# Hybrid Conformer/DeltaNet trunk with a top-2 mixture of experts: new order of the routing, of the first expert pair and of the end, and four scatter banks

## The edit

**Routing.** The router weights get 64 columns per chunk (of which 36 count), and even and odd chunks go to PSUM partitions 0 to 63 and 64 to 127; a matmul with the constant `fold` adds the two and turns the logits. ScalarE normalises the tile (four instructions per tile) in place of VectorE. `route` is cut into `choose`, `exponents` and `weights`, with fewer instructions. The last chunks of the output projection, the router's steps and the ranks and selection of tile 0 are interleaved. The first gather runs in two halves, tile 0 while tile 1 is still being routed, on four banks; the totals for the number of rounds come behind it, and the wait for them (`plan_ready`) moves behind the first half of expert 1's gate/up.

**First pair.** `down` of expert 0 stands between the two halves of expert 1's gate/up, and `load_a` of expert 3 ahead of `load_b` of expert 2.

**Every pair.** `turn_hidden` reads 64 partitions and writes 64 columns per piece; it comes behind `turn_weights`. The scatter uses four banks (2, 7, 5, 6), takes the columns that VectorE copied first (`column`), and waits for ScalarE's copy only at its third piece.

**End.** The last down matrix goes to the buffer `half_a[0]`, its load waits for `a_free`. The spreading of the final gains stands in the last pair. The last `down` runs column half by column half, so that VectorE copies the first while the second runs. VectorE scales tile 0 between the last adds, and eight stores of 256 KB go out.

```diff
+GATHER_FIRST = (5, 6, 4, 7)
+SCATTER_BANKS, LAST_SCATTER_BANKS = (2, 7, 5, 6), (2, 7)
...
+        def column(i):
+            c = (0, 2, 1, 3)[i % 4]
+            return slice(BANK * c, BANK * (c + 1))
...
+            def load_last_d(u):
+                sp.wait_ge(a_free, u + 1)
+                for i in (1, 0):
+                    sp.dma_start(half_a[0][i], down_v[NE - 1, i]).then_inc(d_full[1][i], 16)
...
             def last_pair_of(u):
                 load_b(NE - 2, 1, u)
                 load_d(NE - 2, 0, u)
-                load_d(NE - 2, 1, u)
+                load_last_d(u)
...
             load_a(0, 2, 0, 0)
             load_b(0, 1, 0)
+            load_a(0, 3, 0, 1)
             load_b(0, 2, 0)
             load_d(0, 1, 0)
-            load_a(0, 3, 0, 1)
...
+            def router_product(t, g):
...
+                for k in range(4):
+                    n, side = 4 * g + k, CAP * (k % 2)
+                    last = mm(banks[2][side:side + CAP, P * t:P * (t + 1)], w_rt[:, 36 * n:36 * n + CAP], uTf[g % 2][:, k, :],
+                              start=n < 2, stop=n >= KD - 2)
...
+            last_chunks(0, SLOTS, KD)
+            last_chunks(1, SLOTS, KD)
+            router_turn(1, 0)
+            pe.wait_ge(route_dve, 1)
+            mm(ranks[:, 0:NE], supper, oh1[:, 0, :], start=True, stop=True)
+            mm(ranks[:, NE:2 * NE], ones, oh1[:, 0, :], start=True, stop=False).then_inc(ranks_done, 1)
...
+            first_gather(0, 0)
+            first_gather(0, 1)
+            first_gather(0, 2)
             pe.wait_ge(route_dve, TT)
...
+            mm(ranks[:, NE:2 * NE], supper, oh1[:, 1, :], start=False, stop=True).then_inc(ranks_done, 1)
+            first_gather(0, 3)
+            pe.wait_ge(un_ready, 8)
+            pe.wait_ge(sel_ready, 1)
+            for g in range(4):
+                first_gather(1, g).then_inc(gather_done, 1)
...
             def turn_hidden(u):
-                pe.wait_ge(hid_ready, u + 1)
                 for f in range(KF):
-                    last = tr(banks[2][:, P * f:P * (f + 1)], hid_f[:, f, :], ident)
+                    last = tr(banks[2][:, CAP * f:CAP * (f + 1)], hid_f[CAP:P, f, :], ident[CAP:P, CAP:P])
                 last.then_inc(hid_turned, 1)
...
+            def last_down(p):
...
+                for q in range(2):
+                    for n_f, f in enumerate((2, 3, 0, 1)):
...
+                        last = down_part(half_a[0], 1, n_f, f, q)
+                    last.then_inc((last_down_half, down_done)[q], 1)
...
+            def scatter(p, sb=SCATTER_BANKS):
                 pe.wait_ge(selw_ready, p + 1)
-                pe.wait_ge(y_act, 2 * p + 2)
                 pe.wait_ge(y_dve, 2 * p + 2)
                 for i in range(8):
-                    if i >= 2:
-                        pe.wait_ge(scatter_read, 8 * p + i - 1)
-                    mm(banks[7 if i % 2 else 2], sel_wT[:, P * (i // 4):P * (i // 4 + 1)],
-                       ypair[:, BANK * (i % 4):BANK * (i % 4 + 1)], start=True, stop=True).then_inc(scatter_done, 1)
+                    if i == 2:
+                        pe.wait_ge(y_act, 2 * p + 2)
+                    if i >= len(sb):
+                        pe.wait_ge(scatter_read, 8 * p + i - len(sb) + 1)
+                    mm(banks[sb[i % len(sb)]], sel_wT[:, P * (i // 4):P * (i // 4 + 1)],
+                       ypair[:, column(i)], start=True, stop=True).then_inc(scatter_done, 1)
...
+                def between():
+                    turns(p)
+                    if last_pair:
+                        for k4, bank in enumerate((5, 6, 0)):
+                            final_norm_rows(bank, k4)
+                    if first_pair:
...
+                        down(p, 0)
+                gate_up(p, 1, None if first_pair else lambda: scatter(p - 1), between)
...
                 if last_pair:
                     turn_hidden(2 * p + 1)
+                    final_norm_rows(1, 3).then_inc(fin_turned, 1)
+                    last_down(p)
...
+            for i in range(8):
+                dve.wait_ge(scatter_done, first_added + i)
+                add_block(i, LAST_SCATTER_BANKS)
+                if i == 5:
+                    dve.wait_ge(fin_act, 1)
+                    dve.wait_ge(fin_turned, 1)
+                    scaled(0, 0)
+                elif i > 5:
+                    scaled(0, i - 5)
+            scaled(0, 3)
+            dve.wait_ge(fin_act, 2)
+            for q in range(4):
+                scaled(1, q)
```

More of the change, by code:

```diff
@@ L256, in hybrid_kernel @@
         baT = region_s[0:16, 0:T]
-        lgT = rows[0:36, 0:SEQ]
+        lgT = rows[:, 0:SEQ]
+        fold = cst[:, C_FOLD:C_FOLD + 36]
+        logits_tok = [banks[2][:, SEQ + 36 * t:SEQ + 36 * (t + 1)] for t in range(TT)]
+        ranks = banks[3][:, 0:3 * NE]
         ln_sq = [region_u[:, 2 * SEQ * i:2 * SEQ * (i + 1)].rearrange("p (c n) -> p c n", c=2) for i in range(4)]
@@ L557, in _ @@
                 with sp.Fori(1, rounds) as r:
[L558 removed]
+                    load_a(0, 0, r * NE, 0, True)
                     load_b(0, 0, r * NE)
@@ L846, in _ @@
                 pass
-            second_router = router(1)
-            for q in range(4):
-                for _ in project_out(1, range(SLOTS, KD), [q]):
-                    pass
-                for _ in range((0, 1, 2, 2)[q]):
-                    next(second_router)
-            for _ in second_router:
-                pass
-            pe.wait_ge(route_dve, TT)
-            ranks = banks[3][:, 128:128 + 3 * NE]
-            mm(ranks[:, 0:NE], supper, oh1[:, 0, :], start=True, stop=True)
@@ L860, in _, with last_chunks @@
-            mm(ranks[:, NE:2 * NE], supper, oh1[:, 1, :], start=True, stop=False)
-            mm(ranks[:, NE:2 * NE], ones, oh1[:, 0, :], start=False, stop=True)
+            def last_chunks(q, first, end):
+                for _ in project_out(1, range(first, end), [q]):
+                    pass
+            last_chunks(0, SLOTS, KD)
[3 more added lines that the diff above has]
+            mm(ranks[:, 0:NE], supper, oh1[:, 0, :], start=True, stop=True)
@@ L935, in down @@
                     if n_f % 2 == 0:
[L936 removed]
+                        pe.wait_ge(d_full[x_][f // 2], 16 * (p + 1))
                     for q in range(2):
[L938 to L941 removed]
+                        if hid_before_end is not None and n_f == KF - 1 and q == 1:
+                            pe.wait_ge(hid_ready, hid_before_end + 1)
@@ L992, in _ @@
                     one_round(r)
-            pe.wait_ge(fin_loaded, 16)
-            for k in range(KD):
-                c0 = P * (k % 4)
-                last = mm(banks[(0, 1, 5, 6)[k // 4]][:, c0:c0 + P], ident[0:KD, k:k + 1].to_broadcast([KD, P]), fin_rows,
-                          start=True, stop=True)
-            last.then_inc(fin_turned, 1)
         @block.scalar
@@ L1603, in _, with rank @@
-            dve.memset(hid[:, :], 0.0)
-            dve.wait_ge(route_dve, TT)
-            dve.wait_ge(ranks_done, 1)
-            step(stt(out=rank3[:, :, 0:NE], in0=banks[3][:, 128:128 + 2 * NE].rearrange("p (t n) -> p t n", t=TT), scalar=1.0,
-                     in1=oh1[:, :, :], op0=ALU.add, op1=ALU.mult))
-            step(ts(rank3[:, :, 0:NE], rank3[:, :, 0:NE], -1.0, None, ALU.add))
+            def rank(t):
+                dve.wait_ge(ranks_done, t + 1)
+                step(stt(out=rank3[:, t, 0:NE], in0=ranks[:, NE * t:NE * (t + 1)], scalar=1.0, in1=oh1[:, t, :],
+                         op0=ALU.add, op1=ALU.mult))
+                step(ts(rank3[:, t, 0:NE], rank3[:, t, 0:NE], -1.0, None, ALU.add))
@@ new lines, in _ @@
+            dve.wait_ge(h_loaded, 16)
+            for q in range(4):
+                add_out(0, q)
+            for g in range(4):
+                take_turned(0, g)
+            choose(0)
+            exponents(0)
+            weights(0)
+            add_out(1, 0)
+            add_out(1, 1)
+            take_turned(1, 0)
+            rank(0)
+            select_weights(0, 0)
+            select_gather(0, 0).then_inc(sel_first, 1)
+            add_out(1, 2)
+            take_turned(1, 1)
+            take_turned(1, 2)
@@ L1611, in plan @@
+            add_out(1, 3)
+            take_turned(1, 3)
+            choose(1)
+            exponents(1)
+            rank(1)
+            select_gather(1, 0).then_inc(sel_ready, 1)
+            weights(1)
+            select_weights(1, 0).then_inc(selw_first, 1)
             def plan():
-                step(dve.tensor_reduce(cmx, banks[3][:, 128 + 2 * NE:128 + 3 * NE], AX, ALU.max))
+                dve.wait_ge(totals_done, 1)
+                step(dve.tensor_reduce(cmx, ranks[:, 2 * NE:], AX, ALU.max))
```

306 lines of the change are left out of this document (181 added, 125 removed).

## The computation

```python
glog = t @ w_group + b_group;  gsel = argmax(glog);  p_group = softmax(glog)[gsel]
elog = (t @ w_router + b_router).reshape(-1, 4, 8)[gsel]
top_v, top_i = top_k(elog, 2);  w_k = softmax(top_v) * p_group
comb = scatter of w_k to 32 experts
hid = silu(t @ w_gate[e]) * (t @ w_up[e]) * comb[:, e]
out = out + hid @ w_down[e]          # over all 32 experts
h = rmsnorm(h + out, final_norm)
```

## Baseline

| | us |
|---|---|
| median of three runs | 1646.74 |
| the profiled execution | 1647.11 |
| its span | 1645.1 |
| TensorE matmul busy | 1579.6 |
| VectorE busy | 556.8 |
| ScalarE busy | 236.2 |

### One profiled run, no edit

The page is one execution under the profiler, slowest core; times in us unless marked ns, Lnnn a source line. Parts: engine busy times, 40 slices in busy tenths (PEclk is TensorE's granted clock), DMA queues, the critical chain, the costliest instruction groups (busy, mean ns, idle before and its releaser), DMA issues.

```text
span 1645.1 us, 18763 instructions
## 1 busy us (share of the span) xinstructions
PE 1579.6 (96%) x7669; PEld 876.0 (53%) x7669; DVE 556.8 (34%) x1123; ACT 236.2 (14%) x464; POOL 51.8 (3%) x54
## 2 busy tenths in 40 slices
PE   8999999999989999889999999999999999999995
PEld 6878778777877444433444344344334434434432
DVE  2666243436778313312213212221221321222122
ACT  2024333321110201001000000000100000000012
POOL 0000020202020000000000000000000000000000
PEclk9999999999999999899999999999999999999997
DMA  9632233213223226579999999999999999999963
GB/s 353 208 143 105 103 103 103 67 36 103 103 103 139 117 102 237 215 314 421 427 428 427 430 429 427 428 428 430 428 428 428 430 429 427 428 429 429 428 290 127
DMA packets 64369, 478.40 MB, mean 291 GB/s; under 512 B 11281, under 2 KB 11826, under 8 KB 37170
## 3 DMA queue, kind: packets, MB, share of 16 engines
q1 hardware_dynamic: 64032, 477.52, 70.7%
q10 hardware_dynamic: 290, 0.23, 0.0%
HBM read 475.63 MB, written 2.10 MB: 290 GB/s over the span
## 4 chain that ended last, share of the span: by engine, by line
PE 77%; DMA 15%; DVE 5%; issue 1%; ACT 1%; SPq 1%; POOL 0%; ACTq 0%; DVEq 0%
PE bank L909 20%; PE bank L648 19%; DMA ring<-in_w_up_dram 14%; PE bank L940 10%; PE bank L954 7%; PE bank L777 6%; PE bank L878 4%; PE bank L708 1%; PE bank L715 1%; PE bank L717 1%; PE bank L924 1%; DVE region_m L1444 1%; DMA region_qy<-in_w_down_dram 0%; PE bank L611 0%; DVE region_m L1475 0%
## 5 line engine op out<-in xcount | busy, mean ns | idle before, releaser
L909 PE MATMUL bank<-ring,region_m 128*64 128x512 f32 x2048 | 457.5, 597 | 8.7 <-DMA ring<-in_w_up_dram 8.2
L648 PE MATMUL bank<-region_u,ring 128*128 128x272 f32 (+1 forms) x1536 | 368.7, 393 | 0.0
L648 PEld LDWEIGHTS bank<-region_u,ring 128*128 128x128 f32 x1536 | 285.1, 191 | 51.8 <-issue 0.9
L909 PEld LDWEIGHTS bank<-ring,region_m 128*64 128x64 f32 x2048 | 141.3, 137 | 287.1 <-issue 266.8
L940 PE MATMUL bank<-region_qy,region_s 128*64 128x512 f32 x1024 | 228.0, 598 | 7.0 <-DMA region_qy<-in_w_down_dram 7.0
L940 PEld LDWEIGHTS bank<-region_qy,region_s 128*64 128x64 f32 x1024 | 74.4, 138 | 154.7 <-issue 154.7
L1647 DVE TENSOR_TENSOR region_s<-region_s,bank 64x512 f32<-64x512 f32 x32 | 22.1, 691 | 344.7 <-ACT region_s L1202 344.7
L878 PEld LDWEIGHTS bank<-region_m,region_u 128*128 128x128 f32 x1024 | 117.0, 194 | 14.6 <-issue 12.2
L954 PE MATMUL bank<-region_m 128*128 128x512 f32 x256 | 123.2, 618 | 1.6 <-DVE region_m L1654 1.6
L878 PE MATMUL bank<-region_m,region_u 128*128 128x128 f32 x1024 | 120.0, 279 | 2.3 <-DVE region_m L1632 2.3
L1662 DVE TENSOR_TENSOR region_h<-region_h,bank 128x512 f32<-128x512 f32 x128 | 88.0, 688 | 79.1 <-PE bank L954 79.1
(11 more groups left out here) (253 smaller groups left out, 955.3 us busy)
## 6 DMA issues: line engine op xcount, KB each, us to landing
ring<-in_w_gate_dram SPq DMA_DIRECT2D x64, 2048.0 KB, 11.7
ring<-in_w_up_dram SPq DMA_DIRECT2D x64, 2048.0 KB, 16.1
region_qy<-in_w_down_dram SPq DMA_DIRECT2D x64, 2048.0 KB, 14.6
ring<-in_w_in_dram SPq DMA_DIRECT2D x48, 1024.0 KB, 6.9
ring<-in_w_out_dram SPq DMA_DIRECT2D x12, 1024.0 KB, 4.9
region_qy<-in_w_out_dram SPq DMA_DIRECT2D x4, 1024.0 KB, 11.8
region_qy<-in_x_dram SPq DMA_DIRECT2D x2, 1024.0 KB, 7.5
region_h<-in_x_dram SPq DMA_DIRECT2D x1, 2048.0 KB, 9.5
```

The source lines that it names most:

```text
L648: last = mm(banks[n % 2][:, 0:width], slot[s][:, 512 * k + P * j:512 * k + P * (j + 1)], uT[:, 4 * g + k, T - width:T], start=g == k == 0, ...
L909: last = mm(banks[x_][CAP * v:CAP * (v + 1), :], uTe[:, 4 * g + k, CAP * x_:CAP * (x_ + 1)], w_gu[v][:, k0:k0 + 512], start=g == k == 0, s ...
```

## Measured

The edit saved 2.2% of the run time.

The changed kernel takes 1611.03 us (median of four runs, 1610.18 to 1612.16) against 1646.82 us before (four runs, 1645.59 to 1648.32): ratio 0.9783, 95% interval 0.9766 to 0.98. The profiled execution has a span of 1608.4 us; before it was 1645.1, so the difference to be explained is 36.7 us. The forecast was 1611.

The account below looks back on a forecast made before the run. The prediction took the load stream, its start, hole and tail, to bound the kernel. Routing 9.5, hole 8.5 and end 17.5 sum to 35.5 us less: median about 1611 us, forecast 1603 to 1614 (60%), wider range 1603 to 1622.

Parts of the forecast that it names:

- What bounds the kernel: Expert loop: its end is set by when the load stream becomes continuous and how many loads remain; 58.74 us per pair.
- Routing: From the last output-projection matmul to the first gate/up: 9.5 us less, bounds 5.5 and 13.
- Net 0.3 more: Routing: about 2.3 us of added TensorE work ahead of the last projection matmul, less savings of 0.7 and 1.25.
- The hole: Load stream behind expert 1's second half: 10.8 us standstill closes, a later one of 2.3 remains; 8.5 us less.
- The 1.7 us that the prediction kept without an explanation: First gate/up to landing of expert 31's first half, kernel before: reckoned 891.6 us, trace 893.3; the difference was kept.
- Every pair: nothing: Loop: four scatter banks (0.75 us) and 64-partition turns (perhaps 0.4) shorten TensorE's pair, but the load stream hides it.
- The rival of the falling clock in the loop: Loop: waits in every pair lower TensorE's clock; at 5 us per wait the time is 1664; chance 2%.
- The end: From the landing of expert 31's first half to the span's end: 57.5 us instead of 75.0, 17.5 less.
- last store and the end of the program, 3.1: Behind the last scaling: storing and finishing take 3.1 us, as in the earlier trace, within 16.5 from the last scatter's start.
- the routing did not give half: Rival in routing: an add behind a long choice on VectorE makes TensorE wait; some 5 us lost, 1616; chance 14%.
- the stream was not late: Rival at the first experts: early `load_a` of expert 3 does not close the hole, 8.5 us stay, 1619.5; chance 4%.
- the end gave 1.3 less rather than 7: Rival at the end: VectorE's jump, dearer spreading and a late factor make the gain 7 us less, 1618; chance 15%.

Follow-up runs that it names:

- pair edits back: Changed kernel with the scatter back on banks 2 and 7 and hidden rows turned from 128 partitions again: 1610.64 us, ratio 0.9773 to the kernel before.

## Afterwards

### Why the prediction was right, step by step

**What bounds the kernel** held. DMA is in the chain from 933.81 on, the pair is the period of the loads, and TensorE's edits in the loop are worth nothing (pair edits back: 1610.64).

**That the median, 1611.03, meets the forecast of 1611 so closely is in part luck.** The three parts missed by +2.6, −0.1 and −1.3 us, which together leave 1.2 us of span; and the profiled execution, on which the parts are measured, is the fastest of its four, 0.85 us below their median.

**Routing: 12.1 instead of 9.5, inside the bounds of 5.5 and 13.** Timeline of the changed kernel's routing:

```profile
652.36 0.66 PE L833 MATMUL bank<-region_s,w_rt 128*64 128x128 f32 x8
...
654.65 0.66 PE L833 MATMUL bank<-region_s,w_rt 128*64 128x128 f32 x8 [0.78 <-DVE region_s L1740]
...
656.19 0.22 DVE L1667 SCALAR_TENSOR_TENSOR small<-bank,small,bias 128x4 f32<-128x4 f32 x1 [1.60 <-PE bank L841]
...
658.79 0.25 DVE L1683 SCALAR_TENSOR_TENSOR small<-cst,small,masks 128x32 f32<-128x32 f32 x1
...
659.34 5.01 PE L911 MATMUL bank<-region_m,region_u 128*128 128x128 f32 x40
```

From SP's release the logits are there after 3.7 us (forecast 3.8), the choice takes 2.9 (2.9), ranks and selection 1.5 (1.7), gather and totals 4.2 (5.3): 0.12 us a record instead of 0.14, and totals that cost 0.4, not 0.9. Two terms were mis-sized. One is the gather with its totals, 1.1 too dear. The other is "Net 0.3 more": eight router records take 0.66, not 1.06, so the column halves bring most of the halving of which I took the middle, and SP's release came 0.85 earlier, not 0.3 later. Of that 0.85 no part is certain, since the release moves by up to 3.6 between executions of the same code. The gather in halves is worth 4 to 6 us by its own run. The column halves, the shorter choice and the interleaving were not undone one by one; their shares are read from the profile.

**The hole: 8.4 of 8.5.** `load_a` of expert 3 out 20.8 us after gate/up 0 (forecast 21), the second hole 2.1 (2.3), the landing of expert 31's first half 884.85 us after gate/up 0 (884.8). The 1.7 us that the prediction kept without an explanation are still there, 2.0 by the same reckoning (7.1 + 2.35 + 178 × 4.895 + 2.1 = 882.8), and still unexplained. The runs added what the prediction had not said: both edits are needed.

**Every pair: nothing**, as forecast, with two sizes off. TensorE's pair is 57.8, not 57.2, as the 64-partition turns brought nothing where I had 0.4 and the banks 0.57 where I had 0.75; its wait is at most 0.8 us a pair, 8.0 in eleven pairs, not 1.5. The rival of the falling clock in the loop is out: the clock is 1.00 there with a wait in each pair.

**The end: 16.2 instead of 17.5.** To the start of the scatter 40.8 (forecast 41.0). From there to the end 18.0 (16.5), and the failing term is the "last store and the end of the program, 3.1". Up to the last scaling all is as forecast, 13.3 us (13.4):

```profile
1601.02 2.72 DVE L1867 SCALAR_TENSOR_TENSOR region_u<-region_h,small,bank 128x512 f32<-128x512 f32 x4 [0.27 <-ACT small L1382]
```

The scaling ends at 1603.74, the span at 1608.4: 4.7 us. Where the extra 1.5 is, the DMA view from 1597 to 1609 suggests (queue, kind: packets, MB, share of 16 engines), and behind it the view of the stores' line:

```profile
q1 hardware_dynamic: 1152, 2.10, 47.1%
q8 instruction: 2, 0.03, 1.0%
```

```profile
DMA to landing us min/median/max: 2.4/2.7/4.2
```

Two packets of instructions are loaded among the stores; 1.0% of 16 engines over 12 us is 1.9 us of one engine. In the same view only 7 to 27 GB/s are moved from about 1606.3 on, where the earlier trace rows has 427, and the last store takes 4.2 us to land. It is not the size of the stores: the variant with the spreading at the end makes the same eight, moves the same 2.10 MB in its last twelve microseconds, and has beside it there only

```profile
q14 instruction: 1, 0.01, 0.2%
```

without the q8 packets (the changed kernel has the q14 packet too); its span ends 2.9 us after the last scaling. Two stores of 512 KB for tile 1, with the packets, still took 4.2. The Trainium skill, "Runtime: NRT & Kernel Launch", section "Instruction fetch mechanics", says that an engine's sequencer fetches its instructions in blocks of 16 KiB through a DMA queue of its own; two packets of 0.03 MB together agree with that size. The packets and the longer end go together: twelve of the thirteen profiles have the packets and an end of 4.2 to 4.8 us; the one without them has 2.9, and that of before, also without, 3.1. That they are the cause was not tried. Nor were the last `down` by column halves and the scalings between the last adds undone by themselves; the runs on the end cover the place of the last down matrix and of the spreading.

The rivals: the routing did not give half, the stream was not late, and the end gave 1.3 less rather than 7.

### What to carry to other kernels

When a load stream sets the pace, first look for stretches in which it stands still, and ask for each load in the queue which one ahead of it has the later buffer; a load order and the order of the work that frees its buffers have to be changed together, or the hole only moves. After such a gain ask again, from the last wait to the end, what is left of TensorE's own work: beyond that point a faster stream is worth nothing. Compare single profiles from an event behind the part that varies, not from the start of the span.

### What the runs showed of the hardware that I had not expected

- TensorE's granted clock fell in a stretch without a pause, around 24 records of 16 rows: down to 0.65 over 5 us, 1.6 to 1.7 or 3.3 us lost, in eight of eleven profiles; not seen in the last pair with the records in three groups or moved behind the last scatter, one profile each. The cause stays open.
- Turning 64 partitions is not shorter than turning 128: 1.24 us a pair against 1.16.
- Products on alternating column halves cost less: eight router records of 64 columns took 0.66 us, against 1.06 for the eight of 36 columns before, all on the same side.
- The end behind the last scaling took 4.2 to 4.8 us wherever two instruction packets were loaded among the stores, and 2.9 and 3.1 in the two profiles without; one store of 256 KB then landed after 4.1 to 4.3 us. That the packets are the cause is not shown.
